# A function table loaded by name behind each tanh, in a kernel of gated linear and differential attention

### What does this kernel compute?

```python
def rms_norm(x, g):
    y = x32 * lax.rsqrt(jnp.mean(x32 * x32, axis=-1, keepdims=True) + EPS)
    return (y * g.astype(jnp.float32)).astype(x.dtype)

def gla_block(x, c, s0, norm_g, ada_w, ada_b, w_in, w_g2, b_g, onorm_g, w_out):
    h, (gate,) = ada_mod(x, c, norm_g, ada_w, ada_b, 3)
    q, k, v, z, glow = jnp.split(h @ w_in, ...)
    logg = (jax.nn.log_sigmoid(glow @ w_g2 + b_g) / GATE_NORMALIZER)
    o, s_fin = gla_recurrence(q, k, v, logg, s0)       # exp(cum), exp(differences of cum)
    out = (rms_norm(o, onorm_g) * jax.nn.silu(z)) @ w_out
    return x + gate * out, s_fin

def diff_block(x, c, attend, lam, lam_init, norm_g, ada_w, ada_b, w_in, g_q, g_sub, w_out):
    h, (gate,) = ada_mod(x, c, norm_g, ada_w, ada_b, 3)
    q, z = jnp.split(h @ w_in, [QB], axis=-1)
    o = attend(rms_norm(q, g_q), lam)                  # two softmax maps per head
    o = rms_norm(o, g_sub) * (1.0 - lam_init)
    return x + gate * ((o * jax.nn.silu(z)) @ w_out)
```

### Which lines change?

The change adds three calls, each of which loads the table "natural_log_exp_and_others" behind a tanh: once in the setup, once in each GLA head behind the last conversion of a weight tile, and once in each attention head behind the three tanh. Logarithm and exponential are both in that table.

```diff
                 nc.scalar.activation(cth[:], crow[:], ACT.Tanh, scale=0.5).then_inc(s_cth, 1)
+                act.preload_act_table_set("natural_log_exp_and_others")
                 for t in range(XB, NT + 1):
                     act.wait_ge(s_xps, 2 * (t - XB + 1))
                     load_x(t)
...
                             A_(th[:, u % 2, :], psP[:, b, 0:THIRD], ACT.Tanh, scale=0.5).then_inc(s_pfree, 1)
                         high(i, V_TILE + m, 11 + 3 * m)
+                    act.preload_act_table_set("natural_log_exp_and_others")
                     mod_rows(0)
                     mod_rows(1)
                     modulation(0)
...
                         A_(th[:, j % 2, :], psP[:, b, 0:THIRD], ACT.Tanh, scale=0.5).then_inc(s_pfree, 1)
+                    act.preload_act_table_set("natural_log_exp_and_others")
                     act.wait_ge(s_qn, 2 * i + 1)
                     rstd(1)
```

### Where does the old version spend its time?

The page is one execution under the profiler, slowest core; times in us unless marked ns, Lnnn a source line. Parts: engine busy times, 40 slices in busy tenths (PEclk is TensorE's granted clock), DMA queues, the critical chain, the costliest instruction groups (busy, mean ns, idle before and its releaser), DMA issues. The chain is left out here.

```text
span 1922.0 us, 33033 instructions
## 1 busy us (share of the span) xinstructions
PE 1684.7 (88%) x10523; PEld 1348.0 (70%) x10523; DVE 725.6 (38%) x1323; ACT 722.6 (38%) x1305; POOL 233.8 (12%) x375
## 2 busy tenths in 40 slices
PE   5599999998998969968898998988989889898698
PEld 3388878888888859846666676666756666566598
DVE  5517427526626634322415124151141412415421
ACT  2433134125225232163444344443444434444411
POOL 0010100101100100013021130211302113030000
PEclk7699889979979969989999999999999999999799
DMA  8531232222132142324022130221302213021143
GB/s 299 190 93 45 80 95 71 80 89 77 56 103 66 58 157 80 133 81 121 6 83 66 48 101 7 83 68 46 96 15 83 66 47 99 10 86 55 34 123 90
DMA packets 129200, 157.98 MB, mean 82 GB/s; under 512 B 13442, under 2 KB 104097, under 8 KB 129130
## 3 DMA queue, kind: packets, MB, share of 16 engines
q0 software_dynamic: 23776, 73.46, 12.8%
q1 hardware_dynamic: 94410, 70.54, 12.0%
q10 hardware_dynamic: 10944, 12.98, 2.0%
HBM read 127.33 MB, written 29.59 MB: 82 GB/s over the span
## 5 line engine op out<-in xcount | busy, mean ns | idle before, releaser
L1391 PE MATMUL at_psP<-B,w 128*128 128x352 f32 x768 | 239.5, 468 | 16.1 <-ACTq L1557 16.1
L1391 PEld LDWEIGHTS at_psP<-B,w 128*128 128x128 f32 x768 | 147.6, 194 | 98.5 <-issue 24.3
L1376 POOL DMA_DIRECT2D at_vc<-in_cache_v x256 | 138.3, 540 | 275.3 <-issue 275.3
L1102 PE MATMUL op_ps<-op_G_high,op_w_high 128*128 128x352 f32 x384 | 127.5, 332 | 29.8 <-DVE op_G_low L1172 25.6
L590 PE MATMUL gl_psP<-Hh,gl_w_high 128*128 128x352 f32 x384 | 130.5, 340 | 10.7 <-ACT mod L801 7.3
L1400 PE MATMUL at_psP<-w,B 128*128 128x128 f32 (+1 forms) x1152 | 132.4, 275 | 0.0
L1400 PEld LDWEIGHTS at_psP<-w,B 128*128 128x128 f32 (+1 forms) x1152 | 129.6, 183 | 2.7
L590 PE MATMUL gl_psP<-Hl,gl_w_high 128*128 128x352 f32 x384 | 127.5, 332 | 0.0
L590 PE MATMUL gl_psP<-Hh,gl_w_low 128*128 128x352 f32 x384 | 127.4, 332 | 0.0
L1102 PE MATMUL op_ps<-op_G_low,op_w_high 128*128 128x352 f32 x384 | 125.6, 327 | 0.0
L1102 PE MATMUL op_ps<-op_G_high,op_w_low 128*128 128x352 f32 x384 | 125.4, 326 | 0.0
(11 more groups left out here) (262 smaller groups left out, 3139.4 us busy)
## 6 DMA issues: line engine op xcount, KB each, us to landing
at_kc<-in_cache_k SPq DMA_DIRECT2D x256, 64.0 KB, 1.9
at_vc<-in_cache_v POOLq DMA_DIRECT2D x256, 64.0 KB, 2.2
w<-in_w_in_a POOLq DMA_DIRECT2D x24, 512.0 KB, 5.1
gl_wm<-in_ada_w_b POOLq DMA_DIRECT2D x24, 512.0 KB, 4.5
gl_wm<-in_ada_w_kv POOLq DMA_DIRECT2D x16, 512.0 KB, 6.2
su_w<-in_ada_w_a POOLq DMA_DIRECT2D x6, 1024.0 KB, 10.0
su_w<-in_ada_w_a SPq DMA_DIRECT2D x6, 1024.0 KB, 14.0
scr_xT<-B ACTq DMA_DIRECT2D x1, 4224.0 KB, 18.8
```

Source lines behind the costliest of these rows:

```text
L1102: mm = nc.tensor.matmul(ps[:, u % 2, 0:THIRD], ws[:, b, k, :], thirds(gs[:, k, :])[j], start=(k == 0 and n == 0), stop=(k == KC - 1 and n ...
L1376: pool.dma_start(vc[:, bass.ds(n, 1), :], A["cache_v"][bass.ds(page, 1), :, bass.ds(i, 1), :].rearrange("n p h d -> p (n h) d")).then_inc( ...
L1391: mm = nc.tensor.matmul(psP[:, unit % 2, 0:THIRD], w[name][:, k, :], thirds(src[:, k, :])[unit % 3], start=(k == 0), stop=(k == KC - 1))
```

### How long did it take before?

| | us |
|---|---|
| median of 3 runs (lowest, highest) | 1928.57 (1928.27, 1929.99) |
| span of the profiled execution | 1922.0 |
| TensorE (PE) busy | 1684.7 (88%) |
| VectorE (DVE) busy | 725.6 (38%) |
| ScalarE (ACT) busy | 722.6 (38%) |
| table loads: 69, each 1.283 | 88.5 |

### Did it help?

Run time stayed within half a per cent, down by 0.27%.

| | before | the change |
|---|---|---|
| median of 14 runs (lowest, highest), us | 1930.18 (1921.78, 1932.51) | 1922.88 (1918.28, 1930.72) |
| ratio to before, 95% interval | | 0.9973 [0.9961, 0.9986] |
| span of the profiled execution, us | 1922.0 | 1929.1 |
| its mean granted TensorE clock | 0.920 | 0.910 |
| table loads | 69 | 26 |

The change is faster by 0.27%, 5.2 us of 1930, between 2.7 and 7.5 us. The two profiled executions stand the other way round: the one of before spans only 1922.0 us, and the one of after was the slowest of its 14 (1930.72 us). So their spans can't be compared; what can is what a stretch does at a known clock.

What follows compares the result with a forecast made beforehand. The prediction took TensorE (88% busy) to bound the kernel, so loads count only where it awaits ScalarE. Its terms, 5.1 - 5.1 + 1.5 = +1.5 us, gave 1930 us, no measurable change, range 1926 to 1934 us.

Steps and rivals of the forecast that it cites:

- +5.1 us in the GLA heads: Four GLA heads: the named load falls where ScalarE has no gap, so TensorE waits 1.28 us more for modulation 1 each.
- -5.1 us in four roots: Setup, end of GLA, second norm, end of attention: the load before Exp goes, 4 x 1.28 us less for TensorE.
- +1.5 us in the setup: Setup: the named load stands ahead of the issue of remaining x tiles, which come 1.1 to 2.3 us later.
- nothing in the attention heads: Attention heads: no gain, as TensorE's waits hold no root and the loads lie under its projections.
- its way to "faster": GLA gate and VectorE chain absorb the named load, x tiles lose nothing: 1923.5 us; faster by over 0.2% given 0.13.
- a low clock: TensorE: a low clock after its longer idle time could add one or two us; not in the sum.

### Why was the prediction wrong?

The prediction said: no measurable change, 1930 us, from +5.1 us in the GLA heads, -5.1 us in four roots, +1.5 us in the setup, and nothing in the attention heads. Measured was 1922.9 against 1930.2 us, 0.9973 [0.9961, 0.9986], or -5.2 us. That is near the 1923.5 us that the prediction gave as its way to "faster", but not by that way: the GLA heads did not absorb the named load.

**The main cause of the gain** is exponential's load taken out of four roots: setup norm, end of GLA, second norm, end of attention. This part the prediction had right, as 5.1 us. The time from Ln to Exp fell from 2.45 to 1.17 us, and from the second norm's Ln to the first projection of the attention stage from 16.06 to 14.78 us, in every profile where the load was gone. From the last head's square to the output projection it fell from 14.84 to 13.55 us. With these roots alone changed the kernel was 0.9957 [0.9936, 0.9977], -8.3 us; with everything changed but the GLA call it was 0.9961 [0.9942, 0.9980], -7.5 us. The stages show 4.9 us: the setup's end came at 91.7 us (mean of four profiles) where it was at 92.8 (mean of four), -1.1, and three times 1.28. The Trainium skill, "ScalarE: Activation LUTs", section "What ACT_TABLE_LOAD costs", gives about 2.66 us for every switch, 1283 ns of load and the rest a drain. The 1283 ns agree; the drain does not show here, as taking a load away moved Exp by 1.28 us, and the measurement decides.

**The step that failed outright** is the setup's x tiles. The prediction had them held up by the named load, 1.1 to 2.3 us, "say +1.5 us". Before, ACT's queue began their issue as tanh began:

```profile
15.07 1.06 ACT L336 ACTIVATE su_cth<-su_crow 9x1024 f32<-9x1024 f32 x1 [11.47 <-DMA su_lam<-in_lambda_k]
15.08 10.43 ACTq L329 DMA_DIRECT2D su_xt<-in_x_prompt  x5
...
21.61 3.53 PE L287 MATMUL su_psT<-ident,su_xt 128*128 128x128 f32 x16 [2.45 <-DMA su_xt<-in_x_prompt]
```

After, it does the same, and its three issues end at 16.23 us, before the load does at 17.27:

```profile
14.93 1.30 ACTq L329 DMA_DIRECT2D su_xt<-in_x_prompt  x3
...
15.99 1.28 ACT L337 ACT_TABLE_LOAD   x1
...
21.41 5.37 PE L287 MATMUL su_psT<-ident,su_xt 128*128 128x128 f32 x24 [2.39 <-DMA su_xt<-in_x_prompt]
```

The three tiles with free buffers go out within 1.3 us, while ScalarE computes and loads, and TensorE starts on them at 21.41 us, no later than at 21.61. Ln of the setup's root began at 52.9 us (mean of three profiles with the named load) and at 52.8 us (five without), so the term was about 0.2 us, inside the spread of 52.3 to 53.2. The setup ended 1.1 us earlier, nearly the full 1.28 of its root. The prediction had assumed that a DMA issue written behind a table load waits for the load's end; no row showed that.

**The GLA term was too large and its mechanism too simple.** The prediction made each named load lengthen TensorE's wait for modulation 1 by its 1.28 us, 5.1 us in all. It also read ScalarE as busy without a break there, though it has one gap, 0.60 us at 161.48 us; the load did not fill it (0.80 us after). The load does delay ScalarE by its length, and the wait for the modulation rows grows from 0.47 to 1.89 us. Where TensorE's clock was alike with and without a load there, the head lost 1.4 us: from the gate's last third to the transposed keys it took 22.73 against 21.34 us with the first group of v (the head's projection of its values, which follows the modulation rows) at full speed, and 21.46 against 20.0 us with that group begun at 0.72. What the prediction left out is that the clock was seldom alike. Over the first 6 us of that group it was 0.50 to 0.72 in 15 of 16 heads with a load and in 4 of 16 without. A slower group fills the time in which TensorE waits for modulation 1, 2.56 us in the profile before, and 0.57 us after. So in that stretch the mean head lost 0.84 us (21.96 against 21.12), 3.4 us in four. The last head's chunk loop had more of the low clock as well, up to 2.4 us, and the other loops and projections vary by more than that either way; in sum the stage took 3.8 us longer in the profiles, with a standard error of 3. Whole kernels agree: one redundant load in each head measured +3.5 us, the GLA call alone +2.7 us (4.0 us with the root it shortens put back), and the change without this call gained 3.1 us more than the change. Three middles of 3 to 4 us, though each interval is wide and the term is not shown to differ from 5.1.

**The attention heads** were said to gain nothing, and did: 120.5 against 120.6 us a head, with 32 loads fewer.

**The clock, and what stays open.** The terms that the stages show are -1.1 - 3.84 + 3.8 = -1.1 us. They would have left the kernel near 1929 us, inside the predicted range; measured are -5.2 and, in a second comparison of the same two kernels, -4.4 us [-9.1, +0.2]. So the larger part of the miss lies in a step that the prediction left out of its sum and had on one side only: a low clock was down as a risk that could add a microsecond or two. In the second comparison the change ran at a higher mean granted clock, 0.9195 against 0.9157, and 3.3 us less go with that.

At an equal clock, by a line through 142 executions of all kernels, what is left fits the stages' terms. It is -1.3 us for the change (-1.1 by the stages), +4.0 for one more load in each GLA head (+3.8), +2.9 for the GLA call alone (+2.5), -1.3 for the attention call alone (-1.28), and -5.0 for all but the GLA call (-4.9), each with a standard error of about 1. Only the four roots alone, with -7.0 us, lie 2 us beyond their -4.9. Without that adjustment the whole kernels' middles add up as well: -8.3 for the roots and +3.5 for the GLA loads make -4.8 us.

No run shows why the clock is higher: with the GLA call alone it was not (0.9168 against 0.9170), with the attention call alone half as much (0.9178), and the mean over 12 executions of one kernel is itself uncertain by about 0.001. It is a companion of the time and not shown as its cause. The Trainium skill, "TensorE: Matmul & The Clock Gate", section "HAM oscillation — how this bites in real kernels", tells of kernels that pay for waits between bursts with a low clock as well. The 15 heads with a low clock behind waits of 1.80 to 1.89 and 0.54 to 0.65 us agree with that, but one head kept full speed behind the same waits, and four began the group at 0.72 behind waits of only 0.47 and 0.78 us.

### What carries over to other kernels?

Count a table load only in roots whose result the matrix engine awaits: 43 loads, 55 us, were taken away here, and four of them (5 us) mattered. Place the load that remains where ScalarE waits, not where it works nearly without a gap: the two variants that kept such loads out of the GLA heads measured -8.3 and -7.5 us against -4.4 us for the change, middles that agree while their intervals overlap. And where one kernel's executions spread by 10 us with the clock, a forecast of 1 to 5 us needs a range that holds the clock too, and one profile of each kernel is not a comparison.

### What did the hardware show unexpectedly?

The DMA issues on ScalarE's queue did not wait for the table load or the activation written before them: three went out within 1.30 us from 14.93 us, beside a tanh at 14.92 us and a load at 15.99 us that lasted until 17.27 us.

A load of 1.28 us in a chain that TensorE awaits cost 0.84 us a head on the mean, less than its length, because low stretches of TensorE's clock came at other places: with the load mostly in a group behind which TensorE would have waited anyhow. In the profile of the change modulation 1 came 2.09 us later than before (0.28 us of it already there at the gate's end), and the transposed keys only 0.3 us later, counted from the gate's end. Where the clock was alike it cost 1.4 us. Why the low stretch moved no run shows.
